# Layer 2's modulation parts, moved into the attention steps of layer 1's sample mixing

## The edit

The entries of `("S", 0)` leave `MODULATION`. Each attention step of layer 1's sample mixing now ends with at most one chunk: the chunks of part `m` come in steps 6m+1 to 6m+4 and are summed in `swap`; ScalarE stages the sum in step 6m+5, TensorE turns it in the same bank in step 6m+6, and VectorE copies it in step 6m+7. The chunks are loaded behind the last table, `ISIN`, and ahead of the gates' weights. Helpers shared with the prompt's parts (`modulate`, `turn_modulation`, `stage`) are cut out of the old code.

```diff
-    ("S", 0): {("v", 3): (("ada", 0), ("ada", 1)),
-               ("u", 0): (("modt", 0),),
-               ("u", 1): (("modt", 1), ("ada", 2)),
-               ("conv", 1): (("modt", 2),),
-               ("conv", 5): (("ada", 3),),
-               ("mix", 0): (("modt", 3), ("ada", 4)),
-               ("mix", 1): (("modt", 4), ("ada", 5)),
-               ("hyt", 1): (("modt", 5),)},
 }
+
+def ada_chunk_at(m):
+    part, n = divmod(m - 1, 6)
+    return (part, n) if part < PARTS_ADA and 0 <= n < ADA_CHUNKS else None
+
+def ada_part_at(m, lag):
+    part, n = divmod(m - 1 - lag, 6)
+    return part if n == 0 and 0 <= part < PARTS_ADA else None
...
         take("ISIN", ("full", ("idft", 1)))
+        if i.l + 1 < LAYERS:
+            for m in range(PARTS_ADA):
+                for n in range(ADA_CHUNKS):
+                    take(("ada", m, n), ("half", ("ada", m, n)))
...
+        if l + 1 < LAYERS:
+            o += [(tile_of(l, False), (name, m)) for m in range(PARTS_ADA) for name in ("ada", "modt")]
         o += [(tile_of(l, False), name) for name in ("out0", "out1")]
...
+            # TensorE, at the end of each attention step
+            def next_modulation(i, step):
+                t = tile_of(i.l, False)
+                if ada_chunk_at(step):
+                    m, n = ada_chunk_at(step)
+                    if n == 0:
+                        swap_turn(t, ("ada", m))
+                    mm = modulate(i, swap, m, n)
+                    mm.then_inc(half_used, 1)
+                    if n == ADA_CHUNKS - 1:
+                        pe.drain().then_inc(swap_full, 1)
+                m = ada_part_at(step, ADA_CHUNKS + 1)
+                if m is not None:
+                    swap_turn(t, ("modt", m))
+                    turn_modulation(swap, 1).then_inc(swap_full, 1)
...
+            # ScalarE
+            def next_modulation(i, step):
+                m = ada_part_at(step, ADA_CHUNKS)
+                if m is not None:
+                    act.wait_ge(swap_full, SWAP[tile_of(i.l, False), ("ada", m)] + 1)
+                    stage(swap, 1).then_inc(swap_taken, 1)
...
+            # VectorE
+            def next_modulation(i, step):
+                m = ada_part_at(step, ADA_CHUNKS + 2)
+                if m is not None:
+                    dve.wait_ge(swap_full, SWAP[tile_of(i.l, False), ("modt", m)] + 1)
+                    dve.tensor_copy(mod_next[:, m * KC:(m + 1) * KC, :].rearrange("p (c b) g -> p c b g", b=2),
+                                    turned_modulation(swap)).then_inc(swap_taken, 1)
```

More of the change, by code:

```diff
@@ L354, in chunk_order @@
     take("V", ("full", ("v", i.NT - 1)))
-    modulation_chunks(i, ("v", i.NT - 1), take)
     take("U", ("full", ("u", two - 1)))
-    modulation_chunks(i, ("u", two - 1), take)
     for s in range(3):
@@ L361, in chunk_order @@
         take("WIN", ("taken", ("filt3", i.NT - 1)))
-        for name in (("conv", 5), ("mix", 0), ("mix", 1)):
-            modulation_chunks(i, name, take)
         take("COS", ("full", ("cos", i.NT - 1)))
@@ L865, in bank_of, with staged_before @@
             return ps[:, b * BANK:(b + 1) * BANK]
[L867 to L874, removed]
+        def staged_before(m):
             return (PROMPTS[0], ("modt", m - 2)) if m >= 2 else None
@@ L993, in modulation_weights, with modulation_part @@
                     if kind == "ada":
-                        for n in range(ADA_CHUNKS):
-                            rows_n = w_ada[l, n * ADA_ROWS * P:(n + 1) * ADA_ROWS * P, m * D:(m + 1) * D]
-                            load(i, ("ada", m, n), rows_n.rearrange("(k p) n -> p k n", p=P))
+                        modulation_part(i, m, l)
+            def modulation_part(i, m, l):
+                for n in range(ADA_CHUNKS):
+                    rows_n = w_ada[l, n * ADA_ROWS * P:(n + 1) * ADA_ROWS * P, m * D:(m + 1) * D]
+                    load(i, ("ada", m, n), rows_n.rearrange("(k p) n -> p k n", p=P))
             def first_weights():
@@ L1022, in weights @@
                 load(i, "V", cols_of(w_in, l, COL_V))
-                modulation_weights(i, ("v", i.NT - 1), l + i.sample)
                 load(i, "U", cols_of(w_in, l, COL_U))
-                modulation_weights(i, ("u", i.turns2() - 1), l + i.sample)
                 for s in range(3):
@@ L1030, in weights @@
                         load(i, name, tables[s].rearrange("p (j n) -> p j n", j=STILES))
-                        if name == "WIN":
-                            for turn in (("conv", 5), ("mix", 0), ("mix", 1)):
-                                modulation_weights(i, turn, l + 1)
+                    if l + 1 < LAYERS:
+                        for m in range(PARTS_ADA):
+                            modulation_part(i, m, l + 1)
                 else:
@@ L1127, in turn_rows, with modulate, turn_modulation @@
                     closed(i, kind + (half,), mm)
+            def modulate(i, a, m, n):
+                w = arrived(i, ("ada", m, n), ADA_ROWS, D)
+                for k in range(ADA_ROWS):
+                    for c in range(QUADS):
+                        mm = pe.matmul(a[c * TOKENS:c * TOKENS + 2, 0:YW], cond_t[:, 0:2, n * ADA_ROWS + k],
+                                       w[:, k, c * YW:(c + 1) * YW], start=n + k == 0,
+                                       stop=n == ADA_CHUNKS - 1 and k == ADA_ROWS - 1)
+                return mm
+            def turn_modulation(a, n):
+                for b in range(2):
+                    mm = pe.transpose(a[:, b * P:(b + 1) * P], mod_rows[:, n, b * P:(b + 1) * P], ident)
+                return mm
+            def next_modulation(i, step):
[12 more added lines that the diff above has]
+                    turn_modulation(swap, 1).then_inc(swap_full, 1)
             def modulation(i, name):
@@ L1135, in modulation @@
                         for n in range(ADA_CHUNKS):
[L1136 to L1141, removed]
+                            mm = modulate(i, a, m, n)
                             if n < ADA_CHUNKS - 1:
@@ L1145, in modulation @@
                         pe.wait_ge(*taken_at(ADA if i.kind == "P" and m < 2 else i, ("ada", m)))
-                        for b in range(2):
-                            mm = pe.transpose(a[:, b * P:(b + 1) * P], staging(i, m)[:, b * P:(b + 1) * P], ident)
+                        mm = turn_modulation(a, m % 2)
                     closed(i, (kind, m), mm)
@@ L1225, in mix @@
                     closed(i, ("v", j), mm)
-                yield from modulation(i, ("v", i.NT - 1))
                 for n in range(two):
@@ L1229, in mix @@
                     blocks_of(i, ("u", n), arrived(i, "U"), n * P, h_k, KC)
-                    yield from modulation(i, ("u", n))
                 for n in range(3 * two):
@@ L1241, in mix @@
                     blocks_of(i, ("conv", n), arrived(i, ("B", n // two)), n % two * P, h_k, KC)
-                    yield from modulation(i, ("conv", n))
                 for n in range(two):
@@ L1257, in mix @@
                     closed(i, ("mix", n), mm)
-                    yield from modulation(i, ("mix", n))
                 tiles = i.NT // two
@@ L1270, in mix @@
                     closed(i, ("hyt", n), mm)
-                    yield from modulation(i, ("hyt", n))
                 pe.wait_ge(taps_ready.sem, taps_ready.after(i, 1))
@@ L1470, in sample_attention @@
                         closed(i, ("Y", pair), mm)
+                    if i.l + 1 < LAYERS:
+                        next_modulation(i, m)
             def prompt_attention(i):
@@ L1774, in sine, with stage @@
                 act.activation(hid[0:HID, n, :], hid[0:HID, n, :], ACT.Sin).then_inc(sin_ready.sem, 1)
+            def stage(a, n):
+                for c in range(QUADS):
+                    lo = c * TOKENS
+                    ins = act.copy(mod_rows[lo:lo + 2, n, :], a[lo:lo + 2, 0:YW])
+                return ins
+            def next_modulation(i, step):
[3 more added lines that the diff above has]
+                    stage(swap, 1).then_inc(swap_taken, 1)
             def modulation(i, name):
@@ L1781, in modulation @@
                         a = full(i, ("ada", m))
[L1782 to L1787, removed]
+                        if staged_before(m):
+                            act.wait_ge(*full_at(*staged_before(m)))
+                        took(stage(a, m % 2), i, ("ada", m))
             def conditioning(i):
@@ L1836, in mix @@
                                         ACT.Gelu_apprx_tanh), i, ("u", n))
[L1837 to L1840, removed]
                 tiles = i.NT // two
@@ L2138, in take_tokens, with turned_modulation @@
                                          a[:, :].rearrange("p (k n) -> p k n", k=4)), i, kind + (half,))
+            def turned_modulation(a):
+                return a[:, 0:2 * P].rearrange("p (b c n) -> p c b n", b=2, c=QUADS)[:, :, :, 0:2]
+            def next_modulation(i, step):
[4 more added lines that the diff above has]
```

(4 more changed lines are left out.)

## The computation

```python
def trunk_layer(x, cond, lp, ctx_kv, rope):
    mod = jax.nn.silu(cond) @ lp['w_ada'] + lp['b_ada']            # 1024 x 6144
    sh1, sc1, g1, sh2, sc2, g2 = jnp.split(mod[:, None, :], 6, axis=-1)
    h = rms_norm(x, lp['norm1']) * (1.0 + sc1) + sh1
    proj = h @ lp['w_in']                                          # 1024 x 4768
    ...
    ya = chunk_gating_mlp(za, lp['a_ws'], lp['a_bs'])
    yb = hyena_branch(zb, ...)
    ...                                                            # latent attention, 8 heads
    o_lat = latent_attention(q_lat, q_pe, ckv, kpe)
    ...
    x = x + g1 * (merged @ lp['w_out'])
    h2 = rms_norm(x, lp['norm2']) * (1.0 + sc2) + sh2
    x = x + g2 * peer_ffn(h2, ...)       # 8 heads x 16 experts for each token, rows of two 16384 x 1024 tables
    return x, own_ckv, own_kpe
```

## The kernel as it stood

| | us |
|---|---|
| median of 3 runs | 4686.47 |
| the profiled execution | 4684.9 |
| its span in the profile | 4683.1 |
| TensorE busy | 2955.3 |
| VectorE busy | 2960.4 |
| GpSimd busy | 2562.1 |
| ScalarE busy | 682.4 |

### Its profile

One profiled execution on the slowest core, in us unless ns is written; L12 is line 12 of the kernel. 1 busy time (PEld: TensorE's weight loads), 2 busy tenths in 40 slices (PEclk: granted clock), 3 DMA queues, 4 the chain that ended last, 5 costly groups with the idle time before them and its releaser, 6 DMA issues.

```text
span 4683.1 us, 53385 instructions
## 1 busy us (share of the span) xinstructions
PE 2955.3 (63%) x19175; PEld 1616.9 (35%) x19175; DVE 2960.4 (63%) x6803; ACT 682.4 (15%) x1419; POOL 2562.1 (55%) x2571
## 2 busy tenths in 40 slices
PE   5876888867665655555554698886675564443435
PEld 3342335634443222222321344663444322111111
DVE  2164688676656676755568687767755677666653
ACT  1131153011101001100010205311100101100000
POOL 0013356426656656666656655543565666777775
PEclk7887898978877877777776798998787787655655
DMA  6748878969999999999999886887999999999998
GB/s 230 272 159 314 308 249 311 346 222 375 399 381 380 388 364 394 406 405 405 401 378 372 308 316 220 314 314 248 389 399 384 382 389 372 408 408 404 409 408 326
DMA packets 554551, 1622.54 MB, mean 346 GB/s; under 512 B 52064, under 2 KB 169392, under 8 KB 553010
## 3 DMA queue, kind: packets, MB, share of 16 engines
q0 software_dynamic: 368640, 1342.34, 74.8%
q1 hardware_dynamic: 185074, 276.62, 16.9%
q10 hardware_dynamic: 576, 0.16, 0.0%
HBM read 1616.16 MB, written 2.79 MB: 346 GB/s over the span
## 4 chain that ended last, share of the span: by engine, by line
DMA 36%; PE 26%; DVE 17%; POOL 10%; issue 6%; ACT 3%; DVEq 2%; SPq 1%; PEldq 0%; POOLq 0%; ACTq 0%; PEld 0%
DMA rows<-in_peer_u_dram,idx 28%; PE ps L1175 9%; POOL rows L2739 8%; DVE rows L2615 7%; DMA ring<-in_w_in_dram 4%; PE ps L1182 4%; POOL work L2739 3%; PE ps L1702 2%; DMA ring<-in_w_ada_dram 2%; PE ps L1436 2%; PE ps L1215 1%; DMA rows<-in_peer_v_dram,work 1%; DVE work L2659 1%; PE ps L1289 1%; DVE work L2396 1%
## 5 line engine op out<-in xcount | busy, mean ns | idle before, releaser
L2739 POOL DMA_INDIRECT rows<-in_peer_u_dram,idx x1280 | 1316.8, 1029 | 1507.7 <-DVE dots L2615 938.8
L2615 DVE CUSTOM_DVE_ANT_0 rows<-rows,ps 128x1024 f32<-128x1024 f32 x1024 | 1242.8, 1220 | 974.6 <-DMA rows<-in_peer_u_dram,idx 949.7
L2739 POOL DMA_INDIRECT rows<-in_peer_v_dram,work x586 | 554.3, 946 | 239.2 <-issue 148.3
L1702 PE MATMUL ps<-rows,work 128*32 128x256 f32 x4688 | 476.0, 516 | 326.8 <-DMA rows<-in_peer_v_dram,work 307.2
L1175 PE MATMUL ps<-h_s,ring 128*128 128x256 f32 (+1 forms) x1792 | 488.8, 435 | 68.7 <-DMA ring<-in_w_in_dram 68.7
L2739 POOL DMA_INDIRECT work<-in_peer_v_dram,work x438 | 414.0, 945 | 181.0 <-issue 107.1
L1702 PE MATMUL ps<-work 128*32 128x256 f32 x3504 | 352.7, 505 | 242.1 <-DMA work<-in_peer_v_dram,work 211.2
L1175 PEld LDWEIGHTS ps<-h_s,ring 128*128 128x128 f32 x1792 | 359.9, 203 | 201.5 <-issue 79.9
L2739 POOL DMA_INDIRECT rows<-in_peer_v_dram,idx x256 | 275.8, 1077 | 164.3 <-DVE work L2659 90.5
L1702 PEld LDWEIGHTS ps<-rows,work 128*32 128x32 f32 x4688 | 152.9, 134 | 574.1 <-issue 512.9
L2615 DVE CUSTOM_DVE_ANT_0 rows<-rows,h_p 128x1024 f32<-128x1024 f32 x256 | 312.4, 1223 | 59.9 <-DMA rows<-in_peer_u_dram,idx 38.4
(11 more groups left out here) (297 smaller groups left out, 3631.9 us busy)
## 6 DMA issues: line engine op xcount, KB each, us to landing
ring<-in_w_in_dram SPq DMA_DIRECT2D x92, 1024.0 KB, 13.3
ring<-in_w_ada_dram SPq DMA_DIRECT2D x48, 1024.0 KB, 8.2
ring<-in_peer_wq_dram SPq DMA_DIRECT2D x48, 1024.0 KB, 10.2
ring<-in_w_out_dram SPq DMA_DIRECT2D x24, 1024.0 KB, 10.0
rows<-in_peer_u_dram,idx POOLq DMA_INDIRECT x1280
ring<-in_tables_dram SPq DMA_DIRECT2D x10, 1024.0 KB, 7.9
rows<-in_peer_v_dram,work POOLq DMA_INDIRECT x586
ring<-in_w_branch_c_dram SPq DMA_DIRECT2D x16, 512.0 KB, 11.2
```

What stands on the lines that cost most here:

```text
L1702: mm = pe.matmul(y_acc[to:to + TOKENS, cols], diag[:, (at_n % DIAGS), :], row[:, cols], start=opens(e, part), stop=e >= EXPERTS - QUADS, s ...
L2615: dve.tensor_tensor_reduce(rows[:, s, :], rows[:, s, :], tok, 1.0, 0.0, ALU.mult, ALU.add, dots[:, e:e + 1]).then_inc(rows_u_free, 1)
L2739: pool.indirect_dma_start(to, None, table, bass.IndirectOffsetOnAxis(ap=at_e, axis=0)).then_inc(came, 16)
```

## A guess before measuring

The prediction took the kernel as one serial chain, with layer 1's sample mixing ahead of the gather-bound sample expert stage. It summed -73 us before attention and +43 us of costs to -30, hence 4656 us, between 4625 and 4695.

## Timing with the edit

Run time went down by 1.3%.

The changed kernel takes 4619.65 us, the median of 4 runs (4615.4 to 4629.79), beside 4682.11 us for the kernel before (4676.41 to 4690.61, 4 runs). The ratio is 0.9868 with a 95% interval of 0.9844 to 0.9892, that is 51 to 73 us less. The span of the profiled execution went from 4683.1 to 4617.9 us.

The account below looks back on a forecast made before the run.

Parts of the forecast that it names:

- What goes away at the old place: Before attention, 358.0 to 551.5 us: about 39 us of matmuls, 51 of chunk waits, 10 to 15 of weight waits, roughly 100.
- the first step that failed: Before attention: 193 us become 120, a gain of about 73, after the first projection weight's wait and VectorE's 103.4 us.
- the second step that failed: Attention pays: 35 us of chunks, 6 us of per-part costs and 2 us for late gate weights, 43 in all.
- 35 us of multiplying that finds no gap: In attention, 162 us long: 39.5 us of chunks fit only in part into 29 us of TensorE's gaps.
- 6 us for the bank: In attention, per-part costs: TensorE waits on VectorE for the shared bank, and it drains; another 6 us.
- 2 us for the gates' weights: Gate weights, loaded early before, now wait for the last chunk: 2 us.
- The strongest way to the other side: Gathers and chunks collide in attention, which grows by 85 us; time near 4700 us; slower by over 0.3% had chance 0.15.
- -73 and +43: Sum over the stretch before attention (-73 us) and attention's costs (+43 us): -30 us, hence about 4656 us.

## Looking back

### Why the prediction was right in its direction and wrong in its size

The prediction said faster, 4656 us with a range of 4625 to 4695. The kernel took 4619.65 us, 5 us under the low end, and the gain is 62 us where 30 were forecast.

**The main cause.** At the old place 24 chunks of 1 MB came in the middle of the projection and of the mixing behind it, and TensorE stood and waited for them and for the weights queued behind them. The change puts them where no other weight is loaded. The early stretch, from the end of the values to the transform, fell from 189.4 to 97.2 us, TensorE's idle time in it from 63.5 to 17.7 us. With the parts left out of the changed kernel altogether it took 4601.32 us, so the parts cost 82 us at the old place and cost 18 us at the new one. The cost at the old place is that of the transfers: with the chunk matmuls there cut to a fraction and the loads kept, TensorE was busy 28.7 us less and the kernel took 4680.8 us beside 4683.04, a ratio of 0.9992 (0.9983 to 1.0002). While TensorE waited there for chunk after chunk, from 360 to 390 us, the DMA share was 1.01, at 395 GB/s for chunks and gathers together; 25 MB at that rate would take some 64 us, an estimate from this window. Attention, where the chunks are now, had a DMA share of 0.78 without them.

**What goes away at the old place.** The prediction added 39 us of matmuls, 51 us of chunk waits and 10 to 15 us of weight waits to about 100 us. As time taken from TensorE's stream this held: 39.5, 50.8 and 11.1 us were there, and are gone. As an account of causes it doesn't: the matmuls aren't a cost beside the waits. Cut down, they left chunks that came 5 us apart all the same, and the wait for chunks rose from 50.8 to 72.6 us.

**What stays of the early stretch: the first step that failed.** The prediction gave 27 of the 100 us back, about 10 to the first weight and the rest to VectorE's 103.4 us of work woven with TensorE's, and so came to 120 us, a gain of 73. It was 97.2 us, a gain of 92.2; the gains are to be compared, as the prediction's stretch began 4 us earlier, at 358.0 us. New waits took back 17 us, 8.0 for the first weight and 8.9 for VectorE, and TensorE's other work gave 7 us more, as it fell from 86.3 to 79.6 us while the granted clock of the stretch rose from 0.71 to 0.83. VectorE does bound the stretch now, as it leads the chain of waits and is busy 87.7 of 97.3 us; but the stretch is 10 us longer than that work and not 17, and the work is less. The modulation turns had counted in the dealing of the prompt's expert slots, so without them 47 gathers instead of 56 stand in the stretch. With the old dealing put back in the changed kernel the stretch took 105.2 us, VectorE busy 95.2 of them. So of the 19 us by which the gain was missed, 11 are a bound set too loosely, and 8 are slots that moved out; these came back in part later, and with the old dealing the kernel took 4614.97 us, no more than the changed one.

**What attention pays: the second step that failed.** Forecast were 35 us of multiplying that finds no gap, 6 us for the bank and 2 us for the gates' weights. Attention grew by 19.8 us, 3.5 of them a wait for the first gate weight and 2.2 one for a chunk. The 35 us rested on 39.5 us of chunk matmuls, most of them measured where TensorE idles between them. At the old place a chunk behind a wait took 1.89 us, with a granted clock of 0.58 in the window from 360 to 390 us; in the dense stream of attention, at 0.94, most take 1.05 us and all together 26.2 us. At the old place too a chunk took 1.05 us where it followed 27.7 us of products without a wait. The Trainium skill, "TensorE: Matmul & The Clock Gate", in Part 1, "What's actually happening", has an idle array at 1.2 GHz and a busy one at 2.4 GHz. By that, as an estimate, a chunk priced among waits costs about half in a dense stream, and the trace agrees with 1.89 and 1.05 us.

Nor did even those 26.2 us set attention's length. With the chunk matmuls cut to 8.2 us attention took 183.9 us in place of 187.6. With no transfers, but all matmuls and all turns of the shared bank, it took 179.7 us; with nothing of the parts 169.9 us. So in the changed kernel the transfers cost 7.9 us, 5.7 of them waits for the first gate weight and a chunk, and matmuls and bank together 9.8 us; how these 9.8 divide between the two isn't shown. With the transfers and one small matmul for each, attention took 176.9 us, which agrees, though these small matmuls keep TensorE busy 5.4 us. Of the bank's waits the traces show 5.7 us in which TensorE waits for ScalarE's staging and 2.0 us for VectorE's copy, close to the 6 us forecast. A step of attention passes through three engines in turn, and it is TensorE's busy share (133.2 of 162 us before) that misled: between the thin and the full matmuls TensorE is busy 10 us more and attention is 3.7 us longer, so some 6 of the 10 us fell into time in which TensorE would have waited for the others. The other 8 of the 18 us of added matmuls don't show in TensorE's busy time at all, as its other work took 131.8 us with them and 139.7 without, at a granted clock of 0.94 and 0.89.

**The transform and the gates.** The prediction had nothing for them. The transform took 3.1 us more; TensorE waits 3.0 us in it for a table. It was as long with the parts left out (52.0 us, beside 51.4) and with the old dealing (52.1), so neither the chunks in attention nor the dealing makes this. The gates took 7.1 us more, 5.8 of them in TensorE's waits for projection weights (34.4 in place of 28.6). With the old dealing of slots they took 192.7 in place of 196.6 us, and with no parts at all 193.3, beside 189.5 before. Some 3 to 4 us thus may belong to the slots; the rest is of the size at which single traces differ, and why the weights came later stays open.

**The strongest way to the other side**, gathers and chunks that collide in attention for 85 us, didn't happen. Attention moved 357 GB/s in place of 257, with 82 gathers in place of 81, at a DMA share of 0.93. The Trainium skill, "DMA: Bandwidth & Descriptors", under "Issuing engines are not separate DMA queues", says that transfers run on the same 16 engines and interleave whichever engine started them. That alone would allow a collision; the trace has room for both, as the share was 0.78 before, and a chunk is waited for once, 2.2 us.

The sum by stretches of the traces, rounded: -4.9 (within the spread of that stretch) - 92.2 + 3.1 + 19.8 + 7.1 + 1.7 = -65 us, the difference of the spans. The forecast had -73 and +43: 19 us too little gain in the early stretch, and 13 us too much cost in what follows it (30.0 measured).

### What to carry to other kernels

Weights that a later stage needs are best streamed where the ring is idle, even if the engines there look full: ask first of a stage whether a transfer or an engine ends its waits. Work that an engine does between two late transfers is nearly free where it stands, and where that engine's clock falls while it waits, as TensorE's did here, it is measured too long there, so its busy time must not be carried to another place as it is. Where a schedule deals out other work by a model of each turn, taking turns out of it deals that work anew, and this has to be told apart before a stage's gain is booked.

### What the runs showed of the hardware

The same chunk matmuls took 39.5 us in all where most stood between waits (granted clock 0.71 over the stretch) and 26.2 us within a dense stream (0.94). Leaving out all but 8.2 of these 26.2 us took only 10 us off TensorE's busy time, from 157.98 to 147.89 us, as the granted clock of the window fell from 0.94 to 0.89 and everything else in it ran longer, 139.7 us in place of 131.8: a busy time at one density of work isn't the sum of its parts at another.
